# A hybrid attention layer on eight cores: rotary halves swapped by a VectorE shuffle, ten of fourteen gated heads turned by DMA transposes, and a new order of items

## Chip, cores and metric

The kernel runs on all 8 cores of one Trainium2 chip; each core works on its own share and none sends anything to another. The time is that of the slowest core, in microseconds on the device, as the median of 3 runs.

## What is computed

One layer of a diffusion backbone. Tokens are normalised and modulated, go through one input projection, then through two groups of heads: a bidirectional gated linear attention (GLA, in chunks), and a differential attention (two softmax maps a head, the second subtracted with a learned weight). Both groups are normalised by head, gated with SiLU, concatenated and projected back. Only the latent tokens get the rotary embedding, on queries and keys:

```python
def rotate_pairs(v, cos, sin):
    v1, v2 = jnp.split(v, 2, axis=-1)
    return jnp.concatenate([v1 * cos - v2 * sin, v1 * sin + v2 * cos], axis=-1)

def merge_heads(o_gla, o_diff, gate, gla_gain, diff_gain, lam_init, w_out_l):
    og = rmsnorm(o_gla.astype(gate.dtype), gla_gain).reshape(bsz, n, GLA_WIDTH)
    od = (rmsnorm(o_diff, diff_gain) * (1.0 - lam_init)).reshape(bsz, n, DIFF_WIDTH)
    o = jnp.concatenate([og, od], axis=-1) * jax.nn.silu(gate)
    return jnp.einsum('blm,md->bld', o, w_out_l)
```

## The kernel before

Each core has 12 tiles of 128 tokens: tiles 0 to 3 are two prompts of 256 tokens, tiles 4 and 5 its own 256 tokens of a sample, tiles 6 to 11 the rest of that sample, for which it computes keys, values and states only. Data lie in one SBUF array, called arena, and one PSUM tile, psb, of 8 banks of 512 fp32; so nearly every instruction reads arena<-psb or psb<-arena.

The work is a hand-written list of items, `work_order()`. Every engine walks the same list from top to bottom and issues its own part of each item, so the list sets the order on all five engines, and semaphores do the rest. The bank of an item is chosen from the list at build time (`free_banks`), the one whose last reader stands earliest. PE waits for that reader before it writes.

The items that matter here:

- `gv`, `dv`, `G`, `dp`: projections of eight 512-column matmuls; `dq h`: 8 x (512 + 256) columns, `dk h`: 8 x (512 + 512), two banks each. All matmuls go through the helper at L508 (but av at L769, and go at L718 and L728).
- `rx` and `rr`: rotary of one half of the columns of `dq`/`dk`. ACT copies PSUM to bf16 (L861), PE multiplies by a 128 x 128 matrix R that swaps and signs the halves of each 32 rows, DVE multiplies the plain values by the cosine (L1106) and the swapped ones by the sine (L1115), POOL adds both (L1347). There are 12 pairs: 4 for q with 256 columns and 8 for k with 512.
- `gz`, `gw`, `gc`, `gd`, `od`: decays of the GLA. ACT takes exponentials (L889 to L908), DVE makes khat (L1137) and qtil (L1145), POOL makes ktil (L1356). `gA`, `oA`: the state sums, emptied by DVE (L1161 to L1191). `ga`, `go`: the attention inside a chunk and its output.
- `G`: gate tiles. ACT tanh (L883), DVE (L1129), POOL (L1363).
- `qk`, `av`, `ap`: the differential attention. ACT exponential (L956), DVE normalises (L1247 to L1252).
- `hs` and `hp`: a post, that is the norm and gate of four heads of a tile, half 0 the GLA and half 1 the differential heads. ACT squares, DVE sums (L1207), POOL takes the root (L1371, L1373), DVE multiplies into a buffer ogb (L1232). `ot`: PE turns ogb with the identity, four matmuls of 128 columns, ACT copies them to oT0 or oT1 (L945, L948; L942 for the posts of the sample, which are named "s" and hold one head of two tiles). There are 10 posts of tiles and 4 of "s".
- `op`, `oq`: output projection; `oa`, `fs`, `fn`: residual, norm and store.

Two buffers ogb take turns, so `hp` n waits for the matmuls of `ot` n - 2. POOL's queue carries the loads with a cast, in a fixed order at the start: the weights of dq (`load_weights(1)`) stand behind the x blocks and the constants. SP's queue carries the stores and small loads, in the order of the list.

## Time and profile before

| | us |
|---|---|
| median of 3 runs (265.82 to 268.9) | 266.31 |
| the profiled execution | 265.84 |
| its span on the slowest core, 7 | 264.7 |
| PE / DVE / ACT / POOL busy in that span | 214.6 / 161.1 / 136.2 / 89.3 |

The profile is of one execution. The span runs from a core's first instruction to its last; 1.1 us of the profiled execution's time lie outside of it. Busy times are of one engine; an engine's idle time matters only where the chain of work passes through it.

### The profile page before, as it was taken

What the parts mean: (1) busy time and instruction counts of PE and PEld (TensorE: products, weight loads), DVE (VectorE), ACT (ScalarE), POOL (GpSimd) and SP (SyncE); (2) the same over time, 40 slices, a digit from 0 to 9 for tenths busy, and PEclk for the clock granted to TensorE, in tenths of its full rate; (3) what the DMA queues carried; (4) which work ended last, traced back from release to release, by engine and by line L of the source; (5) the groups of instructions that cost most, each with busy time, mean ns of one, the idle gap of its engine ahead of it and who ended that gap; (6) DMA issues with size and microseconds to landing.
All of it is one profiled execution on the core that took longest, in us unless ns stands there. A gap on an engine that the chain in (4) does not pass through costs nothing.

```text
span 264.7 us, 5127 instructions; the slowest of 8 cores (255.8 to 264.7 us)
## 1 busy us (share of the span) xinstructions
PE 214.6 (81%) x1646; PEld 115.0 (43%) x1646; DVE 161.1 (61%) x331; ACT 136.2 (51%) x235; POOL 89.3 (34%) x112
## 2 busy tenths in 40 slices
...
DMA  6999999999999300991110585989999932136304
GB/s 145 228 163 161 151 159 239 249 200 279 119 260 144 57 2 3 156 162 43 40 42 0 112 130 96 217 169 204 235 162 156 156 83 83 66 119 232 144 0 160
DMA packets 25530, 36.56 MB, mean 138 GB/s; under 512 B 3933, under 2 KB 18464, under 8 KB 25504
## 3 DMA queue, kind: packets, MB, share of 16 engines
...
## 4 chain that ended last, share of the span: by engine, by line
PE 59%; DMA 16%; DVE 9%; issue 6%; POOL 5%; ACT 3%; another core or an unknown queue 1%; DVEq 0%; ACTq 0%; POOLq 0%
PE psb L508 55%; DMA arena<-wab 16%; PE psb L769 3%; DVE arena L1000 2%; POOL arena L1303 1%; DVE arena L1232 1%; ACT arena L827 1%; DVE arena L1249 1%; POOL arena L1373 1%; POOL arena L1371 1%; DVE arena L1285 1%; DVE arena L1263 1%; PE psb L718 1%; POOL arena L1356 1%
## 5 line engine op out<-in xcount | busy, mean ns | idle before, releaser
L508 PE MATMUL psb<-arena 128*128 128x512 bf16 (+8 forms) x1310 | 196.8, 309 | 39.6 <-ACT arena L811 17.8
L508 PEld LDWEIGHTS psb<-arena 128*128 128x128 bf16 (+3 forms) x1310 | 96.6, 100 | 133.7 <-issue 66.9
L956 ACT ACTIVATE arena<-psb 128x1024 bf16<-128x1024 f32 x32 | 31.4, 1021 | 6.5 <-PE psb L508 6.4
L1336 POOL MEMSET arena<- 128x1024 bf16 x3 | 2.7, 951 | 84.3 <-PE psb L508 84.3
L827 ACT ACTIVATE arena<-arena 128x256 bf16<-128x256 f32 (+1 forms) x21 | 12.8, 681 | 20.2 <-DVE arena L1023 18.8
L1000 DVE TENSOR_TENSOR arena<-arena 128x512 f32<-128x512 f32 (+1 forms) x32 | 15.3, 551 | 11.5 <-ACT arena L820 11.5
L769 PE MATMUL psb<-arena 128*128 128x129 bf16 x256 | 18.5, 223 | 1.3 <-ACT arena L956 1.3
L1363 POOL TENSOR_TENSOR arena<-arena 128x512 f32<-128x512 f32 x12 | 15.8, 1328 | 11.1 <-DVE arena L1129 11.1
L1347 POOL TENSOR_TENSOR arena<-arena 128x512 bf16<-128x512 f32 (+1 forms) x12 | 13.2, 1110 | 18.4 <-DVE arena L1115 18.3
L769 PEld LDWEIGHTS psb<-arena 128*128 128x128 bf16 x256 | 15.3, 99 | 5.6 <-issue 4.0
L1106 DVE TENSOR_TENSOR arena<-psb,arena 128x512 f32<-128x512 f32 (+1 forms) x12 | 7.1, 600 | 12.0 <-ACT arena L861 11.5
L1373 POOL TENSOR_TENSOR arena<-arena 128x4 f32<-128x4 f32 x13 | 13.6, 1047 | 1.9
L1371 POOL TENSOR_SCALAR arena<-arena 128x4 f32<-128x4 f32 x13 | 4.8, 368 | 24.5 <-DVE arena L1207 23.9
L871 ACT CAST arena<-psb 128x512 bf16<-128x512 f32 x12 | 7.1, 590 | 11.5 <-PE psb L508 11.5
L883 ACT ACTIVATE arena<-psb 128x512 f32<-128x512 f32 x12 | 7.1, 599 | 10.7 <-PE psb L508 10.7
L861 ACT CAST arena<-psb 128x512 bf16<-128x512 f32 (+1 forms) x12 | 5.9, 514 | 11.0 <-PE psb L508 11.0
L994 DVE TENSOR_TENSOR arena<-arena 128x1024 bf16<-128x1024 f32 (+1 forms) x4 | 3.8, 948 | 12.6 <-DMA arena<-xT 12.6
L1115 DVE TENSOR_TENSOR arena<-psb,arena 128x512 f32<-128x512 f32 (+1 forms) x12 | 6.9, 596 | 5.5 <-PE psb L508 5.4
L1207 DVE TENSOR_REDUCE arena<-arena 128x4 f32<-128x512 f32 (+1 forms) x14 | 8.4, 607 | 2.9 <-ACT arena L924 1.4
L1129 DVE SCALAR_TENSOR_TENSOR arena<-arena,psb 128x512 f32<-128x512 f32 x12 | 8.0, 682 | 2.8 <-ACT arena L883 2.8
L1090 DVE CAST arena<-psb 128x512 bf16<-128x512 f32 x6 | 4.0, 680 | 9.0 <-PE psb L508 9.0
L1232 DVE SCALAR_TENSOR_TENSOR arena<-arena 128x128 bf16<-128x128 f32 x24 | 6.9, 347 | 4.1 <-POOL arena L1373 4.1
(112 smaller groups left out, 241.1 us busy)
## 6 DMA issues: line engine op xcount, KB each, us to landing
...
```

The lines of the kernel that those rows point to most:

```text
L508: return nc.tensor.matmul(out, lhsT=lhsT, rhs=rhs, start=start, stop=stop)
L769: ins = nc.tensor.matmul(psb(it, qb)[:, m * 129:(m + 1) * 129], lhsT=es_[:, m, i * 256 + qb * 128:i * 256 + (qb + 1) * 128], rhs=vap, star ...
L827: a.activation(out=of_block(hT, b)[:, kc, :], in_=xu[b][:, kc, :], func=AF.Identity, bias=modT[:, 0, kc, ii:ii + 1], scale=aT[:, kc, ii:ii ...
L956: a.activation(out=E[n % 4], in_=psb2(it), func=AF.Exp, scale=SCALE_ATT).then_inc(EV[it][0], 1)
L1000: v.tensor_tensor(out=xu[b][:, kc, :], in0=xu[b][:, kc, :], in1=of_block(rstd, b), op=ALU.mult).then_inc(sem("xn"), 1)
L1129: v.scalar_tensor_tensor(out=g_, in0=g_, scalar=1.0, in1=psb(it), op0=ALU.add, op1=ALU.mult).then_inc(EV[it][0], 1)
L1207: v.tensor_reduce(out=ssq[i][:, 0:c], in_=junk2[i][:, 0:c * 128].rearrange("p (h v) -> p h v", h=c), axis=AX.X, op=ALU.add).then_inc(sem(" ...
L1232: ins = v.scalar_tensor_tensor(out=ogb[i][:, h * 128:(h + 1) * 128], in0=oh, scalar=rsh[i][:, h:h + 1], in1=gh, op0=ALU.mult, op1=ALU.mult)
L1347: p.tensor_tensor(out=dst, in0=rt1[(n - 1) % 2][:, 0:nt], in1=rt2[(n - 1) % 2][:, 0:nt], op=ALU.add).then_inc(sem("ropeadd"), 1)
L1363: p.tensor_tensor(out=g_, in0=g_, in1=hg[:, nb:nb + 1, :].to_broadcast([128, 4, 128]), op=ALU.mult).then_inc(sem("G"), 1)
L1371: c = G_.step(p.tensor_scalar(out=ssq[i], in0=ssq[i], scalar1=EPS, scalar2=None, op0=ALU.add))
L1373: p.tensor_tensor(out=rsh[i], in0=ssq[i], in1=mhalf, op=ALU.pow).then_inc(sem("rsh"), 1)
```

## The change

It does five things.

1. `rr` leaves PE, and `rx` leaves ACT. DVE shuffles the 32 rows of each group (lane ^ 16) straight from PSUM into rt2, multiplies PSUM by the cosine into rt1, and in `rr` multiplies rt2 in place by a sine table that holds the sign. POOL's add stays. A bank of dq or dk is now free after DVE's cosine multiply, and the shuffle waits for POOL's add of two items before, as it writes rt2.
2. The ten posts of tiles are turned by a DMA transpose on SP's queue (items `ox`), from ogb to oT0 or oT1. The four posts of "s" stay on PE and ACT.
3. ogb has three buffers; `hp` n waits until post n - 3 is turned, `op` until its two posts have landed.
4. The constants lose R and a block of ones: the second load of them has 132 instead of 388 columns.
5. `work_order()` is written anew in places.

The diff, cut:

```diff
-C_LF01, C_LB01, C_LF16, C_LB16, C_MSF16, C_MSB16, C_ID, C_R, C_ONES, C_ONES16 = [i * 128 for i in range(10)]
+C_LF01, C_LB01, C_LF16, C_LB16, C_MSF16, C_MSB16, C_ID, C_ONES16 = [i * 128 for i in range(8)]
...
-        ("gA", 0), ("gd", 0), ("gd", 1), ("dp", 3), ("oA",), ("G", 0, 2), ("gc", 1), ("G", 0, 3), ("G", 0, 4), ("gc", 2), ("G", 0, 5), ("dv", 8),
+        ("G", 0, 2), ("gd", 1), ("G", 0, 3), ("gw", 4), ("gc", 0), ("gw", 5), ("G", 0, 4), ("gc", 1), ("gA", 0), ("dv", 8), ("gc", 2), ("G", 0, 5),
...
+        def turned(e, post):
+
+            if post[0] == "s":
+                e.wait_ge(*MM[("ot",) + post])
+            else:
+                slot = PNO[post] % 3
+                e.wait_ge(sem("d_ot%d" % slot), 16 * len([p for p in POSTS[slot:PNO[post] + 1:3] if p[0] != "s"]))
...
-                elif k == "rr":
-                    P.wait_ge(sem("d_const"), 32)
-                    _, kind, h, ri = it
-                    n = NTH[("rx",) + it[1:]]
-                    nt = 256 if kind == "q" else 512
-                    P.wait_ge(sem("rxA"), n)
-                    mm(psb(it)[:, 0:nt], constb[:, C_R:C_R + 128], rx[(n - 1) % 4][:, 0:nt], True, True).then_inc(MM[it][0], 1)
...
-                    P.wait_ge(*EV[("ot", T, 0)])
+                    turned(P, (T, 0))
                     if T < 4:
-                        P.wait_ge(*EV[("ot", T, 1)])
+                        turned(P, (T, 1))
...
-                    a.copy(out=rx[(n - 1) % 4][:, 0:nt], in_=psb(src, ri)[:, 0:nt]).then_inc(sem("rxA"), 1)
...
-                    if T == "s":
-                        a.copy(out=oT1[:, 4:6, half, :], in_=pv[:, 0:2, :]).then_inc(EV[it][0], 1)
-                    elif half == 0:
-                        A.wait_ge(sem("khat"), 9)
-                        a.copy(out=oT0[T], in_=pv).then_inc(EV[it][0], 1)
-                    else:
-                        A.wait_ge(*MM[("go", 2)])
-                        a.copy(out=oT1[:, T], in_=pv).then_inc(EV[it][0], 1)
+                    A.wait_ge(*MM[("go", 2)])
+                    a.copy(out=oT1[:, 4:6, half, :], in_=pv[:, 0:2, :]).then_inc(EV[it][0], 1)
...
+                    src = ("d" + kind, h)
+                    V.wait_ge(*MM[src])
+
+                    h_done(V, 2)
                     if n > 2:
                         V.wait_ge(sem("ropeadd"), n - 2)
-                    v.tensor_tensor(out=rt1[(n - 1) % 2][:, 0:nt], in0=psb(("d" + kind, h), ri)[:, 0:nt], in1=rcos[:, c0:c0 + nt],
+                    v.stream_shuffle(out=rt2[(n - 1) % 2][:, 0:nt], in_=psb(src, ri)[:, 0:nt], mask=[lane ^ 16 for lane in range(32)]).then_inc(sem("swap"), 1)
+                    V.wait_ge(sem("d_rope"), 32)
+                    v.tensor_tensor(out=rt1[(n - 1) % 2][:, 0:nt], in0=psb(src, ri)[:, 0:nt], in1=rcos[:, c0:c0 + nt],
                                     op=ALU.mult).then_inc(EV[it][0], 1)
...
-                    v.tensor_tensor(out=rt2[(n - 1) % 2][:, 0:nt], in0=psb(it)[:, 0:nt], in1=rsin[:, c0:c0 + nt], op=ALU.mult).then_inc(EV[it][0], 1)
+                    V.wait_ge(sem("swap"), n)
+                    rot = rt2[(n - 1) % 2][:, 0:nt]
+                    v.tensor_tensor(out=rot, in0=rot, in1=rsin[:, c0:c0 + nt], op=ALU.mult).then_inc(EV[it][0], 1)
...
-                    if n >= 2:
-                        V.wait_ge(*MM[("ot",) + POSTS[n - 2]])
+                    if n >= 3:
+                        turned(V, POSTS[n - 3])
...
-            p.dma_start(out=constb[:, C_R:], in_=const_d[:, C_R:]).then_inc(sem("d_const"), 16)
+            p.dma_start(out=constb[:, C_ONES16:], in_=const_d[:, C_ONES16:]).then_inc(sem("d_const"), 16)
...
+                elif k == "ox":
+                    _, T, half = it
+                    n = PNO[(T, half)]
+                    S_.wait_ge(*EV[("hp", T, half)])
+                    if half == 0:
+                        S_.wait_ge(sem("khat"), 9)
+                    else:
+                        S_.wait_ge(*MM[("go", 2)])
+                    q.dma_start_transpose(out=oT1[:, T] if half else oT0[T], in_=ogb[n % 3]).then_inc(sem("d_ot%d" % (n % 3)), 16)
```

Where instructions move. On DVE, the rotary of dk 1 up to the first item of dk 2, before (L1106 and L1115 the rotary multiplies, L1137 khat):

```order
L1106 TENSOR_TENSOR arena<-psb,arena 128x512
L1137 TENSOR_TENSOR arena<-arena 128x512
L1106 TENSOR_TENSOR arena<-psb,arena 128x512
L1137 TENSOR_TENSOR arena<-arena 128x512 x2
L1115 TENSOR_TENSOR arena<-psb,arena 128x512 x2
L1106 TENSOR_TENSOR arena<-psb,arena 128x512 x2
```

and after (L1091 the shuffle, L1093 and L1102 the multiplies, L1124 khat):

```order
L1091 STREAM_SHUFFLE arena<-psb 128x512
L1093 TENSOR_TENSOR arena<-psb,arena 128x512
L1091 STREAM_SHUFFLE arena<-psb 128x512
L1093 TENSOR_TENSOR arena<-psb,arena 128x512
L1102 TENSOR_TENSOR arena<-arena 128x512 x2
L1091 STREAM_SHUFFLE arena<-psb 128x512
L1093 TENSOR_TENSOR arena<-psb,arena 128x512
L1102 TENSOR_TENSOR arena<-arena 128x512
```

A shuffle stands ahead of each cosine multiply, the sine multiply reads arena alone, and it follows at once on the other half's.

On DVE, from the last rotary items to the first sum of states. Before (L1129 is a gate tile, L1145 qtil, L1182 to L1185 the item gA 0, L1161 and L1166 the item oA):

```order
L1115 TENSOR_TENSOR arena<-psb,arena 128x512
L1106 TENSOR_TENSOR arena<-psb,arena 128x512
L1137 TENSOR_TENSOR arena<-arena 128x512 x2
L1115 TENSOR_TENSOR arena<-psb,arena 128x512
L1137 TENSOR_TENSOR arena<-arena 128x512 x2
L1129 SCALAR_TENSOR_TENSOR arena<-arena,psb 128x512 x2
L1145 TENSOR_TENSOR arena<-arena 128x512
L1182 TENSOR_TENSOR arena<-psb,arena 128x512
L1183 TENSOR_TENSOR arena<-psb,arena 128x512
L1185 TENSOR_TENSOR arena<-arena,psb 128x512
L1161 TENSOR_TENSOR arena<-arena 128x512
L1166 SCALAR_TENSOR_TENSOR arena<-psb,arena 128x256 x6
```

and after the change (L1116 a gate tile, L1148 and L1153 oA, L1132 qtil, L1169 to L1172 gA 0):

```order
L1102 TENSOR_TENSOR arena<-arena 128x512
L1148 TENSOR_TENSOR arena<-arena 128x512
L1153 SCALAR_TENSOR_TENSOR arena<-psb,arena 128x256 x6
L1116 SCALAR_TENSOR_TENSOR arena<-arena,psb 128x512 x2
L1124 TENSOR_TENSOR arena<-arena 128x512
L1132 TENSOR_TENSOR arena<-arena 128x512
L1124 TENSOR_TENSOR arena<-arena 128x512
L1116 SCALAR_TENSOR_TENSOR arena<-arena,psb 128x512
L1132 TENSOR_TENSOR arena<-arena 128x512
L1169 TENSOR_TENSOR arena<-psb,arena 128x512
L1170 TENSOR_TENSOR arena<-psb,arena 128x512
L1172 TENSOR_TENSOR arena<-arena,psb 128x512
```

gA 0 stands behind the third to fifth gate tiles and oA, no longer ahead of them.

On SP's queue, from the stores of the values to the copy of the gates (ndv a store, bmodg, wout, fgain, xtm loads), before:

```order
L1423 DMA ndv<-arena 128x512
L1426 DMA ns<-arena 128x512
L1423 DMA ndv<-arena 128x512 x2
L1430 DMA arena<-bmodg 128x1024
L1432 DMA arena<-wout 128x1024
L1423 DMA ndv<-arena 128x512
L1440 DMA arena<-fgain 128x1024
L1442 DMA arena<-xtm 128x1024 x2
L1436 DMA arena<-arena 64x1024 x2
```

and after:

```order
L1410 DMA ndv<-arena 128x512 x2
L1419 DMA_TRANSPOSE arena<-arena 128x4x128
L1410 DMA ndv<-arena 128x512
L1426 DMA arena<-bmodg 128x1024
L1428 DMA arena<-wout 128x1024
L1410 DMA ndv<-arena 128x512
L1419 DMA_TRANSPOSE arena<-arena 128x4x128
L1436 DMA arena<-fgain 128x1024
L1438 DMA arena<-xtm 128x1024 x2
L1419 DMA_TRANSPOSE arena<-arena 128x4x128 x4
L1432 DMA arena<-arena 64x1024 x2
L1419 DMA_TRANSPOSE arena<-arena 128x4x128 x2
```

The transposes come in between, the first six ahead of the gate copies, and the last four ahead of the first reloads of xtm or between them.

## Rows read from the trace of the kernel before

**Rows 1.** Spans and mean granted TensorE clock of the cores

```profile
core 2: 263.9 us, clock 0.970
...
core 5: 259.3 us, clock 0.956
...
core 7: 264.7 us, clock 0.964
```

**Rows 2.** The page, core 7: busy time; DMA busy tenths in 40 slices

```profile
PE 214.6 (81%) x1646; PEld 115.0 (43%) x1646; DVE 161.1 (61%) x331; ACT 136.2 (51%) x235; POOL 89.3 (34%) x112
...
DMA  6999999999999300991110585989999932136304
```

**Rows 3.** What PE waited for, core 7, 86 to 250 us: us, times, longest

```profile
PE psb L508 <- DMA arena<-win: 3.0, 1, 3.0
PE psb L769 <- ACT arena L956: 1.3, 1, 1.3
PE psb L508 <- DVE arena L1232: 0.9, 2, 0.8
...
PE psb L508 <- ACT arena L861: 0.7, 1, 0.7
PE psb L508 <- POOL arena L1356: 0.6, 2, 0.3
...
PE psb L508 <- DVE arena L1185: 0.6, 1, 0.6
```

**Rows 4.** Timeline of PE at item dq 0: cores 7, 0 and 2

```profile
86.12 6.09 PE L508 MATMUL psb<-arena 128*128 128x512 bf16 x20 [3.00 <-DMA arena<-win]
...
82.37 9.88 PE L508 MATMUL psb<-arena 128*128 128x512 bf16 x62 [0.54 <-DMA arena<-win]
...
85.39 6.83 PE L508 MATMUL psb<-arena 128*128 128x512 bf16 x27 [4.54 <-DMA arena<-win]
```

**Rows 5.** 80 to 100 us: busy, then PEclk, DMA share, GB/s; core 7

```profile
80.00:100.00 20.00, 16.79 (x84) 8.86 (x83) 8.21 (x34) 4.90 (x13) 0.00 (x0) 0.83 0.45 64
```

**Rows 6.** Stages of core 7: PE, PEld, DVE, ACT, POOL busy, PEclk, DMA share, GB/s

```profile
50.00:86.00 36.00, 31.83 (x178) 16.95 (x178) 24.14 (x74) 22.38 (x45) 0.00 (x0) 0.94 1.06 205
...
114.00:155.00 41.00, 39.61 (x264) 19.74 (x263) 30.95 (x50) 22.66 (x43) 18.26 (x15) 1.00 0.36 74
```

**Rows 7.** Chain that ended last, core 7: start, us, what

```profile
183.78 1.73 PE psb L508 x8
185.51 0.45 PE psb L769 x8
```

**Rows 8.** ACT's groups on core 7: busy us, mean ns; the rotary casts

```profile
L861 ACT CAST arena<-psb 128x512 bf16<-128x512 f32 (+1 forms) x12 | 5.9, 514 | 11.0 <-PE psb L508 11.0
```

**Rows 9.** DVE's groups by form on core 7

```profile
L1137 DVE TENSOR_TENSOR arena<-arena 128x512 bf16<-128x512 f32 x9 | 7.4, 845 | 0.0
...
L1106 DVE TENSOR_TENSOR arena<-psb,arena 128x512 f32<-128x512 f32 x8 | 5.4, 688 | 5.6 <-ACT arena L861 5.1 <-POOL arena L1347 0.4
...
L1106 DVE TENSOR_TENSOR arena<-psb,arena 128x256 f32<-128x256 f32 x4 | 1.7, 424 | 6.4 <-ACT arena L861 6.4
```

**Rows 10.** Timeline of core 7 at 141 us

```profile
140.87 2.35 DVE L1137 TENSOR_TENSOR arena<-arena 128x512 bf16<-128x512 f32 x2
...
141.15 1.52 POOL L1347 TENSOR_TENSOR arena<-arena 128x512 bf16<-128x512 f32 x1 [1.96 <-DVE arena L1115]
```

**Rows 11.** POOL's groups by form on core 7: the rotary adds

```profile
L1347 POOL TENSOR_TENSOR arena<-arena 128x512 bf16<-128x512 f32 x8 | 10.3, 1301 | 16.0 <-DVE arena L1115 16.0
```

**Rows 12.** DMA issues: KB each, us to landing

```profile
arena<-ckT POOLq DMA_DIRECT2D x4, 128.0 KB, 8.7
...
arena<-arena SPq DMA_DIRECT2D x2, 256.0 KB, 3.4
```

**Rows 13.** Chain, core 7: post multiplies of (0, 1); output projection 3

```profile
211.23 0.89 DVE arena L1232 x4
...
235.81 3.47 PE psb L508 x16
```

More of the change, by code:

```diff
@@ L373, in build_program @@
         rsin = t.take([128, 1024], F32)
-        rx = [t.take([128, 512], BF16) for _ in range(4)]
         rt1 = [t.take([128, 512], F32) for _ in range(2)]
@@ L384, in build_program @@
         s_inb = t.take([128, 4, 128], BF16)
+        ogb += [t.take([128, 512], BF16)]
         t = again(z7)
@@ L482, in gla_buffers_free @@
             e.wait_ge(sem("ropeadd"), 12)
-            e.wait_ge(*MM[last("rr")])
         def first_weights_done(e):
@@ L1483, in _consts @@
     c[:, C_ID:C_ID + 128] = np.eye(128)
-    R = np.zeros((128, 128), np.float32)
-    for p in range(128):
-        d = p % 32
-        if d < 16:
-            R[p + 16, p] = -1.0
-        else:
-            R[p - 16, p] = 1.0
-    c[:, C_R:C_R + 128] = R
-    c[:, C_ONES:C_ONES + 128] = 1.0
     c[:, C_TM] = -1.0 / 16
```

31 lines of the change are left out of this document (9 added, 22 removed), and 56 rows, old and new, of the table v.

## The prediction

> **What bounds the kernel now.** I read the cores first, then the page, then PE's own rows, then what each wait ends on.
>
> The time is that of the slowest core. Two cores, 7 and 2, stand at 264.7 and 263.9 us; the next, core 5, is at 259.3 [rows 1]. On the page PE is busy 81% of core 7's span; DVE comes second with 61% [rows 2]. In PE's list of waits between 86 and 250 us the first entry is 3.0 us, and no other is over 1.3 [rows 3]. So from 86 us on PE is the chain, and a matmul that goes is worth its own time unless a wait takes its place.
>
> The first entry makes cores 7 and 2 slow. Core 7's PE stands idle 3.00 us before 86.12, until the weights of dq have landed; core 2 stands 4.54 us, core 0 only 0.54 [rows 4]. What follows is slower too: in 80 to 100 us core 7's granted clock is 0.83 on average [rows 5]. PE had stood still for those 3 us when the clock fell to its lower level (1.2 instead of 2.4 GHz): core 7's next 20 matmuls take 6.09 us, 0.30 each, where core 0's 62 take 0.16 each [rows 4]. This start decides which core sets the time, and the change touches it only through the transfers queued ahead of those weights.
>
> The stage that the change rebuilds is 114 to 155 us (dk, rotary, decay sums, first gate tiles): PE is busy 39.6 of its 41 us there, and DVE 31.0 [rows 6]. Behind the last av no engine's order changes, so I leave the tail as it is.
>
> **The change part by part.**
>
> 1. Rotary's matmuls go. 12 leave PE: 8 of 512 columns and 4 of 256. Eight 512-column matmuls in a row take 1.73 us [rows 7], so 0.216 each: 8 x 0.216 + 4 x 0.108 = 2.16 us, all on PE's path.
>
> 2. Ten posts are turned by DMA: 10 x 4 matmuls of 128 columns leave PE. Eight of 129 columns take 0.45 us [rows 7], 0.056 each: 40 x 0.056 = 2.24 us, all on PE's path.
>
> 3. ACT loses 12 casts for rotary, 5.9 us [rows 8], and 10 of 512 columns for the posts, an estimate of 10 x 0.6 = 6 us from the same row. Of this only what PE waited for counts: 0.7 us before 136.35 on the rotary cast [rows 3]. That wait goes with the matmul it fed.
>
> 4. DVE gets 12 shuffles from PSUM, 8 of 512 and 4 of 256 elements. No trace row shows a shuffle. The nearest rows are the multiplies that read the same columns from PSUM, 688 and 424 ns [rows 9]; from above I take twice those, since nothing in the trace says that a permutation runs at the plain rate, and from below half. I take the rows: 8 x 0.69 + 4 x 0.42 = 7.2 us on DVE; the ends are 3.6 and 14.4 us. The Trainium skill's page "VectorE: DVE Perf Modes", section "The perf-mode tier table", gives about 2400 ns for 2048 elements, an estimate of 0.6 us for 512, which would make the sum 6 us.
>  These lie beside PE work: 5.5 of them fall in the stage of 114 to 155, where DVE was busy 31.0 of 41. That makes 36.5 of about 38, so DVE is nearly full and the cover is thin. By hand from the end of dk 0, with 0.6 us for each DVE instruction (back to back they overlap a little), DVE has 37 of them (24 of rotary, 7 khat, 4 copies of dp, 2 gate tiles) = 22.2 us and some 4 us of waits for PE, and is through the last rotary multiply 26 us later. PE ends the second gate tile after 3 dk of 3.46, 3 dp and 2 G of 1.73 each and 4.4 us of small items = 23.4 us. The banks that PE wants in that stretch come free just in time, as they did before, when PE's one wait on DVE there was 0.6 us [rows 3]. I take 0 as cost here; if cover is gone, each us that DVE is late costs PE about one, up to 4 us.
>
> 5. The second rotary multiply has both inputs in SBUF now, before one was PSUM. The khat multiply (L1137) has both in SBUF already: it takes 0.845 us on average, a multiply of PSUM by SBUF of the same size 0.69 [rows 9], and one pair of them ran 2.35 us instead of 1.3 while POOL's rotary add, 1.30 on average, ran 1.52 beside it [rows 10, 11]. So such a multiply and POOL's adds hold each other up. The new multiply stands just behind POOL's add of the item before in three places (q 1 and 2, k 1's halves) and ahead of gw multiplies in two; 4 or 5 times 0.5 us, 2 to 2.5 us on DVE and POOL. It is the reason for the next term.
>  The Trainium skill's page "SBUF — State Buffer", section "Who interferes with whom", says that a DVE instruction with two SBUF inputs contends with a GpSimd one that reads SBUF, and that the second to come blocks until the first ends; by that rule each meeting costs up to a whole POOL add of 1.3 us, and the trace agrees (1.07 us lost in the pair). It speaks against the change and is the first rival below.
>
> 6. The new order puts gA 0 and two gw behind the third and fourth gate tiles. Before, PE stood 0.6 us until DVE's L1185 had emptied gA 0 [rows 3]; now DVE has about 5 us for it. That goes (-0.6). The next late thing is POOL: rotary adds of 1.30 us [rows 11], gate multiplies and ktil (of about the same length, as an estimate) all stand in its one row, and PE already waited 0.6 us for ktil [rows 3]. By hand POOL finishes the second ktil about 38.1 us after dk 0 and PE is at ga 1 at 37.3. With term 5 I put the new wait at 0.8 more than before (bounds 0 and 3).
>
> 7. Early transfers. The second load of constants loses 256 of 388 columns: 128 x 256 x 4 B = 131 KB less ahead of dq's weights, at 205 GB/s in 50 to 86 us [rows 6] 0.6 us. On cores 7 and 2 that is all on the path: -0.6. Bounds: 0, and -3.5 (the 3 us idle becomes short enough that the clock stays up, 20 x 0.14 = 2.9 us more).
>
> 8. Late waits. In the differential attention PE waits 1.3 us for ACT's exponentials and 0.9 for the post multiplies [rows 3]. Four of ACT's post copies leave this stage. I take -0.5, bounds 0 and -2.2, since most of these waits are on DVE chains that stay.
>
> 9. The transposes: 128 KB each, from SP, in one line behind stores. No row shows one. Near rows: the copy of the gates inside SBUF (256 KB) lands 3.4 us after issue, and 128 KB of ckT under load 8.7 us [rows 12]. I take 3.5; bounds are 1.7 (half the bytes of the first) and 8.7. Up to post 5 each has 10 us and more (hp waits for the transpose three posts back). The tight one is post (0, 1): its multiplies end at 212.1 [rows 13] and op 0 needs it; the new order puts 5 us of PE work between. 3.5 us fits, cost 0. For 128 x 128 the Trainium skill's page "VectorE: DVE Perf Modes", section "The three transpose paths", gives 1309 ns; four of those would be 5.2 us, still on the edge.
>
> Sum on the profiled execution (265.84 us, span 264.7): -2.16 -2.24 -0.7 -0.6 +0.8 -0.6 -0.5 = -6.0, so 259.8. The median of the runs shown is 266.31, 0.5 above that execution, so **260.3**, 2.3% less. A measurement of this kernel tells about 2% (5.3 us, a border at 261.0) from no change.
>
> **The rivals.**
>
> *DVE and POOL take it back.* Shuffle above 0.68 us, or the port conflicts of term 5 at a whole add each (5 x 1.3 = 6.5 us, some 4 of it beyond cover). For it: DVE at 36.5 of 38. Against: PE's waits on DVE in that stage were 0.6 us at 31 of 41, and the new order gives DVE more room at gA 0. PE would idle 2 to 5 us more between 130 and 160: 262 to 265.5, and 264 as its likeliest time.
>
> *More comes off than the terms.* The clock stays up on core 7 and core 2, or the new order also removes the 2.2 us of late waits and the ktil wait. Against the first: core 2 idles 4.54 us and would still idle 3.9. Either gives 256.5 to 258.5; I put 257.5.
>
> *The transposes are slow; this ends on the other side.* They run one after the other. Between the end of post (0, 1) at 212.1 and op 3 at 235.8 [rows 13] lie 23.7 us for four, so the point from which they decide is 5.9 us each in line. At 9 us each the last lands at 212.1 + 36 = 248.1, 12.3 late: 260.3 + 12.3 = 272.6, slower by over 2%. The ckT row speaks for it, but that was at a DMA share near 1, and after 215 us the queues are nearly idle [rows 2].
>
> *It does not do what it says* (PE's count does not fall by 52): I see no way, since the order shows them gone.
>
> **How the numbers follow.** Chances: forecast (258.5 to 262) 0.50, DVE and POOL 0.25, more off 0.16, slow transposes 0.09. Predicted 260.3. The range leaves out the slow transposes and a little of the others: 256.5 to 265.8. Faster by over 2%: 0.16 plus two thirds of 0.50, 0.49; slower by over 2% 0.06 (most of the last rival); within 2% 0.45.
>
> **What would show each step.** PE 52 matmuls fewer, no PE wait on an ACT rotary cast; shuffle rows at 0.6 to 0.7 us; the new multiply at 0.68 mostly, with some at 1 to 1.9 beside POOL; PE waits of 114 to 160 us no more than 2 us in all; PE idle before dq on the slow cores about 0.6 us shorter; transposes landing in 2 to 5 us; DVE 7 us more busy, ACT 11.6 less. The prediction is wrong if PE idles over 3 us in the rotary stage, if op 0 to op 3 wait on SP's queue, or if another core than 7 or 2 sets the time with its start unchanged.

## The result, and the profile after

| | before | after |
|---|---|---|
| median, 4 runs each | 267.01 | 278.56 (276.52 to 279.12) |
| ratio, 95% interval | | 1.0443 (1.0393 to 1.0493) |
| profiled execution | 265.84 | 276.52 |

The change makes the kernel 4.4% slower. The forecast was 260.3, with a range that ended at 265.8.

The cores of the changed kernel, the answer to [rows 1]:

```profile
core 0: 272.9 us, clock 0.957
...
core 3: 275.5 us, clock 0.958
core 4: 268.9 us, clock 0.938
```

Before, two cores stood above 260 us. Now all eight lie between 268.9 and 275.5, so the loss is not a late start of one core. The page's busy times and its DMA digits, core 3, to set beside [rows 2]:

```profile
PE 210.2 (76%) x1594; PEld 112.6 (41%) x1594; DVE 172.7 (63%) x355; ACT 127.2 (46%) x213; POOL 92.4 (34%) x112
...
DMA  5999999998999007940119188999999640644604
```

PE has its 52 matmuls and 4.4 us less, exactly as worked out, and the span is 10.8 us longer. So the loss is idle time and clock. The span as a whole compares core 3 with core 7, which did not begin their work at the same time; the table below takes that out. PE's waits on core 3 between 86 and 250 us, the view of [rows 3]:

```profile
PE psb L514 <- DMA arena<-wmod: 9.9, 1, 9.9
PE psb L514 <- DMA arena<-win: 3.1, 1, 3.1
PE psb L514 <- DVE arena L1153: 2.4, 1, 2.4
PE psb L769 <- ACT arena L939: 1.6, 2, 1.1
PE psb L514 <- DVE arena L1116: 1.0, 1, 1.0
PE psb L514 <- DVE arena L1172: 1.0, 1, 1.0
PE psb L514 <- POOL arena L1343: 0.9, 1, 0.9
```

The first row was not in the list before: PE waits 9.9 us for a load of modulation weights, in front of item `gr 1`. L1153 is oA, L1116 a gate tile, L1172 an item gA (gA 1, as the wait ends at 161.9 us), L1343 ktil, L939 the exponentials. The window ends at 250 us and leaves out the last wait for an exponential, which came at 243.9 us before and at 256.6 now. Over the whole span PE waits three times for them, before once for 1.3 us:

```profile
PE psb L769 <- ACT arena L939: 3.0, 3, 1.4
```

The chain of waits of core 3, by time, shows the load from its issue on:

```profile
195.31 21.84 DMA arena<-wmod
217.15 0.14 issue
217.28 3.57 PE psb L514 x8
```

The load of 1 MB is 21.84 us under way, and the eight matmuls behind the wait take 3.57 us where eight took 1.73 in [rows 7]. The clock in the same place (columns as in [rows 5]):

```profile
205.00:212.00 7.00, 2.41 (x31) 1.66 (x29) 4.42 (x8) 2.06 (x3) 1.26 (x2) 0.94 1.51 147
212.00:222.00 10.00, 4.72 (x23) 2.20 (x24) 1.02 (x2) 0.00 (x0) 0.00 (x0) 0.53 0.61 93
```

The second piece holds the last 5.3 us of the wait and the first 4.7 us of work behind it. The granted clock averages 0.53 in it, so it was at its lower level (1.2 instead of 2.4 GHz) for nearly all of both.

The wait in front of `gr 1` is 0.8, 5.1, 10.5, 9.9, 0, 4.0, 3.7 and 4.4 us on cores 0 to 7. Before it was nothing on any core: the load landed 0.1 to 2.2 us before PE came to it, so there was hardly any reserve. On core 0, where the load was 12.8 us under way, another wait came behind it, for the transpose of a post that `op 0` needs:

```profile
PE psb L514 <- DMA arena<-arena: 3.0, 1, 3.0
```

Core 4 has the same (3.9 us). On these two cores the first transpose of the second half is 7.6 and 7.9 us under way; on the other six, where PE comes later because of `gr 1`, it is 3.0 to 4.6 and nothing waits for it.

The transposes on core 3, then DVE's and POOL's groups (POOL's adds answer to [rows 11]):

```profile
L1419 SPq DMA_TRANSPOSE arena<-arena x10: 1174/1267/3295, 166.7 to 238.2; - x10
...
DMA to landing us min/median/max: 2.5/8.4/17.7
```

```profile
L1124 DVE TENSOR_TENSOR arena<-arena 128x512 bf16<-128x512 f32 x9 | 9.1, 1015 | 0.2 <-ACT arena L885 0.2
...
L1102 DVE TENSOR_TENSOR arena<-arena 128x512 f32<-128x512 f32 x8 | 6.2, 781 | 0.0
L1091 DVE STREAM_SHUFFLE arena<-psb 128x512 f32<-128x512 f32 x8 | 5.9, 733 | 0.0
...
L1091 DVE STREAM_SHUFFLE arena<-psb 128x256 f32<-128x256 f32 x4 | 1.8, 442 | 0.0
```

```profile
L1334 POOL TENSOR_TENSOR arena<-arena 128x512 bf16<-128x512 f32 x8 | 10.9, 1370 | 16.2 <-DVE arena L1102 16.1
```

The three numbers after the first colon are the shortest, median and longest time that SP is busy with one issue, in ns.

To see where time goes on all cores I cut each trace at the end of the last matmul of five items: dq 0, dk 0, the last gate tile G (0, 5), gr 0 and av (2, 1, 5). The table has, for each stretch, the median over the eight cores in us, worked out from the trace. Its first row is the kernel before. In some executions the cores of one die run slower than the others; the ratios leave these out, and so does the table the profiles of e5 and e14, of which single numbers come from the other die.

| | dq 0 to dk 0 | dk 0 to G | G to gr 0 | gr 0 to av | av to the end | sum (from to) |
|---|---|---|---|---|---|---|
| before | 23.0 | 39.0 | 52.9 | 20.1 | 37.5 | 173.3 (171.6 to 173.8) |
| after | 22.6 | 39.5 | 53.2 | 28.2 | 37.0 | 182.2 (179.9 to 186.7) |
| e1 shuffle only | 22.7 | 46.8 | 51.8 | 20.1 | 36.9 | 179.3 (176.7 to 180.7) |
| e2 transposes only | 23.1 | 39.0 | 53.4 | 25.4 | 36.8 | 181.6 (176.2 to 185.8) |
| e3 no transposes | 22.7 | 39.5 | 55.5 | 25.9 | 37.5 | 181.3 (179.8 to 182.8) |
| e4 plain copies | 22.7 | 39.5 | 54.1 | 21.4 | 38.5 | 176.1 (173.7 to 176.7) |
| e6 DMA, half 0 | 23.1 | 39.0 | 53.9 | 25.1 | 36.8 | 179.4 (172.8 to 183.1) |
| e7 DMA, half 1 | 23.0 | 39.0 | 52.9 | 23.6 | 36.7 | 175.2 (173.3 to 177.6) |
| e8 three buffers | 22.7 | 46.8 | 51.8 | 20.2 | 38.1 | 179.3 (176.2 to 180.7) |
| e9 idle shuffles | 23.0 | 42.9 | 52.1 | 20.6 | 36.7 | 175.9 (174.7 to 176.4) |
| e10 shuffle in PSUM | 25.2 | 40.2 | 51.9 | 20.1 | 36.9 | 175.3 (174.0 to 177.6) |
| e11 order only | 29.3 | 41.5 | 55.8 | 26.0 | 37.4 | 189.9 (189.5 to 191.1) |
| e12 shuffle for q | 22.7 | 38.8 | 52.0 | 20.8 | 36.9 | 172.0 (170.6 to 173.9) |
| e13 DMA, first four | 23.1 | 39.0 | 53.3 | 20.4 | 36.7 | 174.8 (171.7 to 179.8) |

e1 to e14 are the experiments below. The sum of the changed kernel is 8.9 us more, and 8.1 of these stand between gr 0 and av, the stretch with the late load. Ahead of it the change gains nothing, though 36 of the 52 matmuls (rotary's 12 and the 24 of six posts, 3.5 us) are gone from there. On the slowest cores: core 3 began earlier than core 7 had (dq 0 ends at 89.3 instead of 91.1), and took 186.2 us from there instead of 173.6. The median start of the eight cores is 87.6 after 85.3, but it is 88.3 in e2, whose work up to dq 0 is that of the kernel before; so that goes with the execution.

### The profile page after: what moved, and what is told of

Same layout as the page of the kernel before. It is cut to its first block, busy times and chain, and to the rows that moved or that the text cites. A ratio compares the mean times of both kernels' runs of the same rounds, so it can differ in the third digit from the quotient of the medians.

```text
span 275.5 us, 4975 instructions; the slowest of 8 cores (268.9 to 275.5 us)
## 1 busy us (share of the span) xinstructions
PE 210.2 (76%) x1594; PEld 112.6 (41%) x1594; DVE 172.7 (63%) x355; ACT 127.2 (46%) x213; POOL 92.4 (34%) x112
## 3 DMA queue, kind: packets, MB, share of 16 engines
q1 hardware_dynamic: 11312, 14.97, 22.1%
## 4 chain that ended last, share of the span: by engine, by line
PE 45%; DMA 27%; DVE 11%; issue 6%; POOL 5%; ACT 3%; another core or an unknown queue 1%; DVEq 0%; SPq 0%; ACTq 0%; POOLq 0%
PE psb L514 42%; DMA arena<-wab 16%; DMA arena<-wmod 8%; DMA ndv<-arena 3%; PE psb L769 2%; POOL arena L1360 1%; POOL arena L1290 1%; DVE arena L1102 1%; DVE arena L1153 1%; DVE arena L1132 1%; POOL arena L1358 1%; DVE arena L1219 1%; ACT arena L939 1%; DVE arena L1250 1%
## 5 line engine op out<-in xcount | busy, mean ns | idle before, releaser
L514 PE MATMUL psb<-arena 128*128 128x512 bf16 (+8 forms) x1258 | 191.5, 313 | 52.5 <-ACT arena L811 18.2
L514 PEld LDWEIGHTS psb<-arena 128*128 128x128 bf16 (+3 forms) x1258 | 93.8, 100 | 143.2 <-issue 75.9
L939 ACT ACTIVATE arena<-psb 128x1024 bf16<-128x1024 f32 x32 | 31.7, 1023 | 22.7 <-PE psb L514 22.5
L827 ACT ACTIVATE arena<-arena 128x256 bf16<-128x256 f32 (+1 forms) x21 | 12.8, 682 | 22.6 <-DVE arena L1006 20.2
L769 PE MATMUL psb<-arena 128*128 128x129 bf16 x256 | 19.2, 222 | 3.6 <-ACT arena L939 3.0
L1334 POOL TENSOR_TENSOR arena<-arena 128x512 bf16<-128x512 f32 (+1 forms) x12 | 13.8, 1152 | 21.0 <-DVE arena L1102 21.0
L1350 POOL TENSOR_TENSOR arena<-arena 128x512 f32<-128x512 f32 x12 | 16.3, 1368 | 10.1 <-DVE arena L1116 10.1
L1358 POOL TENSOR_SCALAR arena<-arena 128x4 f32<-128x4 f32 x13 | 4.9, 375 | 38.5 <-DVE arena L1194 38.1
L1360 POOL TENSOR_TENSOR arena<-arena 128x4 f32<-128x4 f32 x13 | 15.7, 1208 | 1.9
L860 ACT CAST arena<-psb 128x512 bf16<-128x512 f32 x12 | 7.1, 592 | 13.2 <-PE psb L514 13.0
L872 ACT ACTIVATE arena<-psb 128x512 f32<-128x512 f32 x12 | 7.1, 597 | 11.0 <-PE psb L514 11.0
L1116 DVE SCALAR_TENSOR_TENSOR arena<-arena,psb 128x512 f32<-128x512 f32 x12 | 8.0, 680 | 3.2 <-ACT arena L872 3.2
L885 ACT ACTIVATE arena<-psb 128x512 f32<-128x512 f32 x9 | 5.3, 596 | 9.9 <-PE psb L514 9.2
L989 DVE TENSOR_TENSOR arena<-psb,arena 64x512 f32<-64x512 f32 x4 | 2.7, 687 | 11.2 <-PE psb L514 11.2
L1124 DVE TENSOR_TENSOR arena<-arena 128x512 bf16<-128x512 f32 x9 | 9.1, 1015 | 0.2 <-ACT arena L885 0.2
L1236 DVE TENSOR_TENSOR arena<-psb,arena 128x512 f32<-128x512 f32 x12 | 8.3, 692 | 1.3
L811 ACT ACTIVATE arena<-arena 128x1024 bf16<-128x1024 f32 (+2 forms) x8 | 8.9, 1163 | 0.0
```

Of the source, the lines that this page charges most:

```text
L514: return nc.tensor.matmul(out, lhsT=lhsT, rhs=rhs, start=start, stop=stop)
L769: ins = nc.tensor.matmul(psb(it, qb)[:, m * 129:(m + 1) * 129], lhsT=es_[:, m, i * 256 + qb * 128:i * 256 + (qb + 1) * 128], rhs=vap, star ...
L811: a.activation(out=of_block(sqb, b)[:, hf * 4:k1, :], in_=xu[b][:, hf * 4:k1, :], func=AF.Square).then_inc(sem("sqA"), 1)
L827: a.activation(out=of_block(hT, b)[:, kc, :], in_=xu[b][:, kc, :], func=AF.Identity, bias=modT[:, 0, kc, ii:ii + 1], scale=aT[:, kc, ii:ii ...
L939: a.activation(out=E[n % 4], in_=psb2(it), func=AF.Exp, scale=SCALE_ATT).then_inc(EV[it][0], 1)
L1124: v.tensor_tensor(out=khat[u].rearrange("p (a b) -> p a b", a=2), in0=kv, in1=ew[n % 2].rearrange("p (a b) -> p a b", a=2), op=ALU.mult).t ...
```

## Experiments

My theories. T1: the transposes hold up the weight loads of 165 to 215 us, and PE waits for those. T2: the shuffle fills DVE and POOL in the rotary stage. T3: the new order itself costs. All ratios are to the kernel before on the same chip, whose own median went from 263.6 to 267.0 between chips, so a time can miss its range through the chip alone; the ratio tells. Ratios and times are formed apart, so a ratio is not always the quotient of two medians. In the cuts from the list, line breaks are set so that the old and the new line hold the same items.

**e1: the shuffle alone.** The changed kernel with the old `work_order()`, the ten posts again as `ot`, which PE and ACT turn:

```diff
-        ("qk", 0, 0, 0), ("qk", 0, 1, 0), ("ga", 4), ("G", 1, 0), ("ox", 1, 0), ("go", 1), ("ga", 5), ("hs", 2, 0), ("hs", 3, 0), ("G", 1, 1),
+        ("qk", 0, 1, 0), ("ga", 4), ("G", 1, 0), ("ot", 0, 0), ("go", 1), ("hs", 2, 0), ("ga", 5), ("hs", 3, 0), ("ot", 1, 0), ("G", 1, 1),
```

> The old order of items, posts turned by PE and ACT as before, only rotary by the shuffle (12 matmuls and 12 casts fewer). T1 (the transposes hold up the late weight loads and with them PE): no transposes, so 262 to 267, and the mod 5 weights land near 205 us as before. T2 (DVE and POOL are late in the rotary stage): 271 to 277, with PE idle 4 us or more between 115 and 160. T3 (the new order itself costs it): 262 to 267, PE idle under 2 us there.

271.64 us, ratio 1.0141 (1.0056 to 1.0225). The stretch dk 0 to G takes 46.8 instead of 39.0, with 1.7 us of matmuls less in it. PE's waits on core 7 (L1100 is the cosine multiply, L1179 gA 0, L885 an exponential of the decays):

```profile
PE psb L514 <- DVE arena L1100: 2.6, 2, 1.8
PE psb L514 <- DVE arena L1179: 2.3, 1, 2.3
...
PE psb L514 <- ACT arena L885: 1.9, 1, 1.9
```

and two pieces of the same core, with the clock:

```profile
142.00:147.00 5.00, 3.07 (x41) 1.73 (x42) 5.00 (x7) 4.21 (x7) 1.69 (x3) 0.78 0.00 0
...
152.00:157.00 5.00, 5.00 (x20) 2.07 (x19) 4.01 (x8) 1.58 (x3) 0.11 (x1) 0.69 0.78 116
```

DVE is busy all of 142 to 147 while PE is busy 3.07 of 5: the cover is gone. The granted clock averages 0.78 and 0.69 in these pieces, in and behind the waits (6.8 us in all). T2 holds for the shuffle by itself. The time lies at the foot of T2's range, so neither T1 nor T2 was the whole.

**e2: the transposes alone.** The kernel before, in its order, with three buffers ogb:

```diff
-        ("ap", 1, 0), ("qk", 1, 2, 0), ("G", 1, 5), ("qk", 1, 3, 0), ("av", 1, 1, 0), ("ot", 4, 0), ("ot", 5, 0), ("ap", 1, 1), ("qk", 2, 0, 0),
+        ("ap", 1, 0), ("qk", 1, 2, 0), ("G", 1, 5), ("qk", 1, 3, 0), ("av", 1, 1, 0), ("ox", 4, 0), ("ox", 5, 0), ("ap", 1, 1), ("qk", 2, 0, 0),
```

> The old order and rotary by matmul, only the ten posts turned by DMA transposes, three head buffers. T1: 272 to 279, PE waits 5 us or more for the third d_w1 load before gr 1 or for the output weights at op 0. T2: 262 to 265, the 40 matmuls' 2.2 us come off. T3: as T2.

275.45 us, ratio 1.0295 (1.0223 to 1.0368): T1. Core 7, then core 6 (L1241 are post multiplies that wait until a head buffer is turned):

```profile
PE psb L517 <- DMA arena<-wmod: 5.9, 1, 5.9
PE psb L517 <- DMA arena<-arena: 3.4, 1, 3.4
```

```profile
DVE arena L1241 <- DMA arena<-arena: 7.5, 1, 7.5
...
PE psb L778 <- DVE arena L1241: 7.1, 1, 7.1
```

Three waits in three places, and which one strikes differs from core to core: the load, op 0's transpose, and a head buffer that is still being turned.

**e3: the change without the transposes.** The changed kernel with `ot` for all posts. I placed each `ot` a few items behind its `hp`:

```diff
-        ("av", 1, 2, 0), ("ap", 1, 1), ("hp", 5, 0), ("ox", 5, 0), ("ap", 1, 2), ("qk", 2, 0, 2), ("gr", 0), ("av", 1, 3, 0), ("qk", 2, 0, 3),
+        ("qk", 2, 0, 1), ("av", 1, 1, 0), ("hp", 4, 0), ("av", 1, 2, 0), ("ap", 1, 1), ("hp", 5, 0), ("ap", 1, 2), ("qk", 2, 0, 2), ("ot", 4, 0),
```

> The changed kernel with the ten posts turned by PE and ACT again (each a few items behind its multiplies, as the old order had them), shuffle, three buffers and the rest of the new order kept. T1: 263 to 268, mod 5 weights land near 205 us, no wait over 2 us before gr 1. T2 and T3: 273 to 278.

274.24 us, ratio 1.0278 (1.0249 to 1.0308). The load is no longer late (8.8 to 11.4 us), yet the time is T2's and T3's. But part of it is my placing. Core 3:

```profile
PE psb L514 <- DVE arena L1226: 2.4, 1, 2.4
PE psb L514 <- DVE arena L1160: 2.4, 1, 2.4
PE psb L514 <- POOL arena L1350: 2.1, 1, 2.1
```

The first is `ot` (1, 1), which I put too close behind its multiplies. oA and ktil (the other two) stand in the changed kernel too. The run can't price the order.

**e4: plain copies for transposes.**

```diff
-                    q.dma_start_transpose(out=oT1[:, T] if half else oT0[T], in_=ogb[n % 3]).then_inc(sem("d_ot%d" % (n % 3)), 16)
+                    q.dma_start(out=oT1[:, T] if half else oT0[T], in_=ogb[n % 3].rearrange("p (h t) -> p h t", h=4)).then_inc(sem("d_ot%d" % (n % 3)), 16)
```

> The changed kernel with each of the ten transposes replaced by a plain copy of the same 128 KB inside SBUF, on the same queue at the same place; the posts of tiles are not turned, so the output is computed from unturned heads. If T1 holds through the bytes or the queue that they share: 274 to 280, as the changed kernel. If it holds through the transposition itself (its many small packets): 264 to 269, copies land within 4 us. T2 and T3: 274 to 280 either way.

269.60 us, ratio 1.0112 (1.0039 to 1.0184). That speaks for the transposition itself, though the time is 0.6 us above that range and the copies land later than the 4 us it named. Only the kind of DMA differs from the changed kernel, and 3.3% of its 4.4 are gone; gr 0 to av falls from 28.2 to 21.4. Core 3, the copies:

```profile
L1419 SPq DMA_DIRECT2D arena<-arena x10: 465/474/633, 166.1 to 224.5; - x10
...
DMA to landing us min/median/max: 2.0/4.5/12.7
```

The third load into w1 (issue to landing, all cores) takes 9.2 to 12.7 us here, 12.1 to 22.1 in the changed kernel, 9.1 to 11.2 before. PE waits for it on two cores, 0.1 and 0.9 us. A copy also holds SP for less than half as long as a transpose does; this run doesn't separate the two.

What is left of the loss, 1.1%, wasn't taken apart. On core 3 it shows as waits that the old order doesn't have at these places: 0.9 us for a gate tile ahead of gr 0, and 1.1 and 0.4 us for exponentials behind it.

**e5: as many small pieces as a transpose, not turned.**

```diff
-                    q.dma_start_transpose(out=oT1[:, T] if half else oT0[T], in_=ogb[n % 3]).then_inc(sem("d_ot%d" % (n % 3)), 16)
+                    q.dma_start(out=(oT1[:, T] if half else oT0[T])[:, :, 0:127], in_=ogb[n % 3].rearrange("p (h t) -> p h t", h=4)[:, :, 0:127]).then_inc(sem("d_ot%d" % (n % 3)), 16)
```

> As the run with plain copies, but each copy moves 127 of the 128 columns of each head, so that it falls into 512 pieces of 254 bytes instead of 128 of 1 KB; the posts of tiles are not turned and the last column of each head is left out, so the output is of such heads. If the number of small packets is what makes the transposes dear (T1a): 274 to 279, copies landing in 7 us or more and the third d_w1 load late. If it is the transposition as such (T1b): 268 to 271, as the plain copies.

270.25 us, ratio 1.0104 (1.0017 to 1.0192): T1b. 512 pieces of 254 bytes land in 2.3 to 14.9 us on core 3 (median 7.6), slower than the copies and hardly faster than the transposes. But the load takes 12.1 to 13.7 us on cores 0 to 3, and gr 0 to av 22.0 to 24.6, where the copies have a median of 21.4 and the transposes 28.2. Kernels with no such DMA at all (e1, e9, e10, e12) have the load at 9.8 to 13.2. So the number of packets is at most a small part of it, and most comes with the transposition.

The packets in the traces agree. A transpose is 512 packets of 256 bytes there, so e5 has the same number of nearly the same size. But the mean packet of the first six transposes takes 38 to 61 ns on cores 0, 3 and 7 of the changed kernel, and 24 to 25 ns in e5.

**e6 and e7: one half of the posts each by DMA**, the kernel before otherwise: e6 the six posts of half 0, e7 the four of half 1, whose first line this is:

```diff
-        ("av", 2, 0, 3), ("av", 2, 0, 4), ("av", 2, 0, 5), ("hp", 1, 1), ("ot", 0, 1), ("ap", 2, 0), ("ot", 1, 1), ("hs", "s", 0), ("hs", 2, 1),
+        ("av", 2, 0, 3), ("av", 2, 0, 4), ("av", 2, 0, 5), ("hp", 1, 1), ("ox", 0, 1), ("ap", 2, 0), ("ox", 1, 1), ("hs", "s", 0), ("hs", 2, 1),
```

> The old order, rotary by matmul; the six GLA posts are turned by DMA, the four differential ones by PE and ACT. T1 (cost through the loads of 165 to 215 us): the whole cost is here, 270 to 276, with PE waiting for the mod 5 weights or for a head buffer. If the cost lies at op 0 (a transpose too late for the output projection): 265 to 268.

> The old order, rotary by matmul; only the four differential posts are turned by DMA, after most loads have landed. T1: 264 to 268, PE waits 0 to 3 us at op 0 for post (1, 1) or (0, 1). If the cost lies at op 0: 269 to 274.

e6: 272.90 us, 1.0233 (1.0118 to 1.0348). e7: 268.90 us, 1.0117 (1.0044 to 1.0189). e6 is within T1's range. Core 7 of e6, waits and transposes:

```profile
PE psb L517 <- DMA arena<-wmod: 5.9, 1, 5.9
```

```profile
L1441 SPq DMA_TRANSPOSE arena<-arena x6: 1175/1414/3100, 175.1 to 201.3; - x6
...
DMA to landing us min/median/max: 10.0/14.9/20.3
```

Core 7 of e7:

```profile
PE psb L517 <- DMA arena<-arena: 3.1, 1, 3.1
```

```profile
L1441 SPq DMA_TRANSPOSE arena<-arena x4: 1176/1182/2203, 212.4 to 228.6; - x4
...
DMA to landing us min/median/max: 2.5/2.9/4.4
```

Beside loads a transpose lands 10.0 to 20.3 us after issue here (6.6 to 20.5 over all cores of e6); with the queues nearly idle in 2.5 to 4.4 (2.5 to 4.9 over all cores of e7). Yet e7 missed T1's 264 to 268 and lies just below the other range: even 4.4 us is too late for op 0. The larger part of the cost is half 0's, the smaller is at op 0.

**e8: three buffers each for the rotary products**, on e1.

```diff
-                    if n > 2:
-                        V.wait_ge(sem("ropeadd"), n - 2)
+                    if n > 3:
+                        V.wait_ge(sem("ropeadd"), n - 3)
...
```

> The shuffle alone in the old order, with three buffers each for the plain and the swapped products instead of two, so that a shuffle no longer waits for POOL's add of two items before. T2a (the wait of the shuffle on POOL makes PE wait 1.7 us at dp 1): 1 to 2 us below the shuffle alone, the wait before dp 1 gone. T2b (DVE's added 8 us in a full stage): within 0.7 us of it, with the waits at gA 0 and oA unchanged.

273.48 us, 1.0263 (1.0195 to 1.0332), dk 0 to G 46.8 as in e1; PE's wait at dp 1 goes from 1.75 to 1.49 us. T2a falls: the shuffle's wait on POOL is not what costs. T2b said within 0.7 us of e1; the sum of the stretches is the same (179.3), but the ratio is 1.2% higher, with intervals that overlap, and that is not explained.

**e9: 12 shuffles that do nothing**, in the kernel before.

```diff
...
+                    v.stream_shuffle(out=idle[:, 0:nt], in_=psb(("d" + kind, h), ri)[:, 0:nt], mask=[lane ^ 16 for lane in range(32)]).then_inc(sem("swap"), 1)
                     v.tensor_tensor(out=rt1[(n - 1) % 2][:, 0:nt], in0=psb(("d" + kind, h), ri)[:, 0:nt], in1=rcos[:, c0:c0 + nt],
```

> The kernel before, with 12 shuffles added on DVE at the place where the change has them (from the bank of dq or dk, ahead of the cosine multiply); they write to a buffer that nobody reads, and rotary is still done by PE's matmuls. T2b (DVE's time in a full stage is what costs): PE loses 5 to 7 us between dk 0 and the last gate tile as in the shuffle alone, 270 to 274. T2c (the price is the sine multiply's two inputs from SBUF beside POOL): 265 to 268.

269.46 us, 1.0102 (1.0050 to 1.0153). dk 0 to G takes 42.9, 3.9 more, on every core. 8 x 0.73 = 5.9 us of DVE in that stretch cost PE 3.9. That is DVE's time alone. e1's stretch is 7.8 longer with 1.7 us of matmuls less in it, 9.5 like for like, so DVE's time is some two fifths of it. T2b's range of 270 to 274 was just missed, and T2c's 265 to 268 too: each names a part.

**e10: shuffle in place in PSUM**, on e1; the sine multiply reads PSUM, the bank is free after it.

```diff
-                    v.stream_shuffle(out=rt2[(n - 1) % 2][:, 0:nt], in_=psb(src, ri)[:, 0:nt], mask=[lane ^ 16 for lane in range(32)]).then_inc(sem("swap"), 1)
...
+                    v.stream_shuffle(out=psb(src, ri)[:, 0:nt], in_=psb(src, ri)[:, 0:nt], mask=[lane ^ 16 for lane in range(32)]).then_inc(sem("swap"), 1)
...
-                    v.tensor_tensor(out=rot, in0=rot, in1=rsin[:, c0:c0 + nt], op=ALU.mult).then_inc(EV[it][0], 1)
+                    v.tensor_tensor(out=rt2[(n - 1) % 2][:, 0:nt], in0=psb(("d" + kind, h), ri)[:, 0:nt], in1=rsin[:, c0:c0 + nt], op=ALU.mult).then_inc(EV[it][0], 1)
```

> The shuffle alone in the old order, but it shuffles the bank in place, behind the cosine multiply; the sine multiply then reads PSUM and SBUF as before, and the bank is free after it. T2c: 266 to 269, below the shuffle alone. T2b: as the shuffle alone or above it, 270 to 275, since DVE has as many instructions and the banks come free later.

268.20 us, 1.0033 (0.9999 to 1.0066): T2c's range. dk 0 to G falls from 46.8 to 40.2, while dq 0 to dk 0 rises by 2.5, as the banks are held longer. The sine multiply takes 683 ns here and 820 in e1, and the khat multiplies 799 and 821. That is 1.3 us of DVE in all, against 4.1 us of PE. So the longer multiplies can be part of it; how much wasn't taken apart, since the edit also moves when a bank comes free, and waits and a lower clock come on top.

**e11: the new order alone.** The kernel before, rotary by matmul and posts by PE, with the list of e3, of which this line matters:

```diff
-        ("rx", "q", 2, 1), ("dq", 3), ("gz", 1), ("gz", 2), ("rr", "q", 1, 1), ("rr", "q", 2, 1), ("rx", "q", 3, 1), ("dk", 0), ("rr", "q", 3, 1),
+        ("rr", "q", 1, 1), ("rr", "q", 2, 1), ("gz", 2), ("dq", 3), ("rx", "q", 3, 1), ("rr", "q", 3, 1), ("dk", 0), ("rx", "k", 0, 0), ("gw", 8),
```

> The kernel before with the new order of items alone (the ten posts turned by PE a few items behind their multiplies, rotary by matmul). T3 (the new order costs by itself): 269 to 274, with waits over 1 us behind 195 us. If the new order only makes room for DVE: 264 to 268, and dk 0 to the last gate tile in 39 to 40 us.

282.94 us, 1.0592 (1.0543 to 1.0642), above T3's range. The new order puts `rr` right behind `rx`, which suits an `rr` that PE skips; a PE that has to do it waits for the cast each time (2.6 us for L861 in four waits on core 3). dq 0 to dk 0 takes 29.3. This order can't be had without the shuffle, so e11 prices something that the change doesn't do. What the order does with the shuffle is e4 against e1, the nearest pair: 7.3 us less in dk 0 to G, 2.3 more up to gr 0 and 1.3 more up to av, although e4's PE turns no posts of tiles.

**e12 and e16: the shuffle for q only**, the old order, k by matmul. e16 is the same kernel, measured again.

```diff
+                    if kind == "q":
+                        V.wait_ge(*MM[("dq", h)])
...
+                        v.stream_shuffle(out=rt2[(n - 1) % 2][:, 0:nt], in_=psb(("dq", h), ri)[:, 0:nt], mask=[lane ^ 16 for lane in range(32)]).then_inc(sem("swap"), 1)
```

> The old order; the shuffle only for the four rotary items of q (256 columns, in 90 to 112 us, where DVE has room), the eight of k by matmul as before. T2b: no cost, 4 x 0.11 us less on PE: 264 to 267. If the shuffle costs wherever it stands: 267 to 270.

> The same kernel as the run with the shuffle for q alone, measured again with more rounds: 264.5 to 266.5, ratio below 1.000 if that gain was real.

265.75 us, 0.9953 (0.9914 to 0.9993), and 261.97, 0.9965 (0.9928 to 1.0002). The second time is below its range, as the kernel before is at 263.6 on that chip. Two measurements give 0.4% less, about 1 us, and the second interval just touches 1. The two stretches with rotary are 0.3 and 0.2 us shorter, with no new wait in them, which is the size of the matmuls that go. The stretch up to gr 0, where nothing was changed, is 0.9 us shorter too, nearly as in e9 (0.8), so part of the gain may not be the shuffle's. Where DVE has room, these shuffles cost nothing that can be seen.

**e13 and e14: which of the six GLA posts?** The kernel before; e13 has the posts of tiles 0 to 3 by DMA, e14 those of 4 and 5, by the line that e2 shows:

```diff
-        ("qk", 0, 3, 0), ("ap", 0, 1), ("ot", 2, 0), ("dv", 5), ("av", 0, 2, 0), ("ap", 0, 2), ("hs", 4, 0), ("qk", 1, 0, 0), ("ot", 3, 0),
+        ("qk", 0, 3, 0), ("ap", 0, 1), ("ox", 2, 0), ("dv", 5), ("av", 0, 2, 0), ("ap", 0, 2), ("hs", 4, 0), ("qk", 1, 0, 0), ("ox", 3, 0),
```

> The old order, rotary by matmul; only the GLA posts of tiles 0 to 3 are turned by DMA, (4, 0) and (5, 0) by PE. T1 overlap (a transpose holds up only the loads in flight beside it): the third d_w1 load, issued near 193 us, takes 9 to 12 us as before, PE's wait before gr 1 is under 2 us; what is left is av 0's wait on a head buffer or on cv. 266 to 269. T1 backlog (the delay of the earlier loads is carried on): wait before gr 1 of 4 to 6 us, 270 to 273.

> The old order, rotary by matmul; only (4, 0) and (5, 0) are turned by DMA. They are issued about when the third d_w1 load is under way. T1 overlap: that load takes 13 to 18 us, PE waits 3 to 6 us before gr 1, 269 to 272. T1 backlog: 266 to 268, wait under 2 us.

e13: 266.99 us, 1.0136 (1.0089 to 1.0183). e14: 264.76 us, 1.0033 (0.9986 to 1.0080). The load takes 9.1 to 13.5 us on seven cores of e13 and 15.9 on core 4, where PE waits longest:

```profile
PE psb L517 <- DMA arena<-wmod: 4.9, 1, 4.9
```

In e14 it takes 11.7 to 12.6 on cores 4 to 7, and PE waits 0.5 to 1.3 us. In e6, with all six, it took 11.4 to 18.8, and PE waits on every core, 0.4 to 5.9 us. Neither expectation came true as it stood. e13 lengthens the load clearly on two cores (0 and 4, waits of 2.5 and 4.9 us). What e14 shows lies within the 9.8 to 13.2 of kernels without such DMAs, and its interval holds 1. The two ratios together (1.7%) are most of e6's 2.3%, but which part does what isn't settled.

**e15: two places that looked free.** e12, and posts (2, 1) and (3, 1) by DMA:

```diff
-        ("op", 1), ("qk", 2, 2, 1), ("qk", 2, 2, 2), ("av", 2, 1, 4), ("av", 2, 1, 5), ("ap", 2, 1), ("ot", 2, 1), ("ot", 3, 1), ("av", 2, 2, 0),
+        ("op", 1), ("qk", 2, 2, 1), ("qk", 2, 2, 2), ("av", 2, 1, 4), ("av", 2, 1, 5), ("ap", 2, 1), ("ox", 2, 1), ("ox", 3, 1), ("av", 2, 2, 0),
```

> The shuffle for q's rotary alone, and posts (2, 1) and (3, 1) turned by DMA at a time when the queues are nearly idle and op 2 and op 3 are far; the rest as before. What is learnt so far says no new wait, 8 x 0.056 us less on PE than with the q shuffle alone: 264.5 to 266.5, ratio 0.990 to 0.997. If a transpose costs wherever it stands: 266 to 269.

263.16 us, 0.9984 (0.9949 to 1.0019), the ratio just above its range. No new wait, but no gain over e12 either: 0.45 us of matmuls is less than the measurement tells.

## Why the prediction was wrong

**PE's savings (terms 1 to 3): size right, worth nothing here.** PE works 4.4 us less and the wait on the cast is gone. But they were summed as time off the path while the path moved to other engines.

**DVE's cover (term 4) failed.** The shuffles' own size was nearly right: 733 and 442 ns, 7.7 us in all for 7.2 forecast. 733 is above the 0.68 us at which the rival "DVE and POOL" was to set in, and so was the forecast's own 0.69. The text called the cover thin, named up to 4 us and then took 0, although its count by hand had DVE through after 26 us and PE after 23.4. e9 gives 3.9 us for the same shuffles without any gain. What decides is each bank in turn, where DVE was now late (1.75 us at dp 1, 2.3 at oA in e1). In the change the new order brings the stretch back to 39.5, against 39.0 before, with a wait for oA in it (2.4 us); the 1.7 us of matmuls that are gone from it are used up so. Behind it comes ktil (0.9 to 2.1).

**Port conflicts (term 5): the sum right by luck.** In the changed kernel khat takes 1015 ns on average after 845 in [rows 9], the sine multiply 781 ns after 683: 9 x 0.17 + 8 x 0.10 = 2.3 us, within the 2 to 2.5 forecast. But those were to come from four or five meetings at the new multiply. One by one on core 3, seven of the eight long sine multiplies take 0.68 us and one 1.50; of the nine khat multiplies three take 1.44 to 1.75, before only one did. By the Trainium skill's page "SBUF — State Buffer", section "Who interferes with whom", the second to come waits for the whole of the other. The single rows agree in the main: each is 0.8 to 1.1 us longer, and POOL's instructions beside them take 1.3 to 1.6. The sine multiply met a gate multiply (L1350, at 138.6 us), not a rotary add. e10, without the second such multiply, takes most of e1's loss away, but it also moves when a bank comes free.

**gA 0 (term 6): the wait went, others came.** PE doesn't wait for gA 0 any more, as forecast; the 1.0 us for L1172 is gA 1's, which the new order puts nearer. ktil's wait is 0.3 to 1.5 us more, 0.8 forecast. The 2.4 us for oA, which the new order puts ahead of the third gate tile, were not in the sum at all.

**Early transfers (7) and late waits (8).** Term 7 can't be seen among starts that differ by 6 us from core to core. Term 8 went the other way: PE waits 3.0 us for the exponentials, 1.3 before, and as long as before for the post multiplies (1.0 and 0.9).

**The transposes (term 9): the step that turned the sign.** The landing was put at 3.5 us with a bound of 8.7, and the cost at 0; the median on core 3 is 8.4. But the error was to ask only who waits for a transpose. Six of them, issued from 166.7 us on, run beside loads in POOL's queue, which the prediction didn't look at. They slow the load that gr 1 needs, which had a reserve of 2.2 us at most; where that wait is short, a transpose comes late for op 0. Of the 8.9 us that are lost, 8.1 stand in that stretch. With copies in their place it is 1.3 us longer than before instead of 8.1, and the ratio 1.0112 instead of 1.0443. That they do it is shown by that exchange; how isn't.

**The rival "slow transposes"** had the sign and even the neighbourhood (272.6), for another mechanism, so that is luck. It saw four transposes in line ahead of op 3 and a border of 5.9 us each. In e7 those four land within 4.4 us, and PE waits for a transpose once, at op 0. The rival "DVE and POOL" was right for the shuffle alone in the old order (e1), where PE idles 6.8 us; in the changed kernel the new order takes most of that back. It was priced as what might happen instead of, not on top of, the other: with e4's copies, which leave the transposes' cost out, the kernel is still at 1.0112 and not at the forecast 0.977.
